# Reordered transfers and matmuls around the GLU projection of a one-core hybrid decoder step

## The chip, the cores and the metric

The kernel runs on one core of one Trainium2 chip. The metric is the device time of one execution in microseconds (us). The core has a matrix engine (TensorE, PE in the profile, with its weight loads as PEld), a vector engine (VectorE, DVE), a scalar engine (ScalarE, ACT), GpSimd (POOL) and SyncE (SP), which here issues nearly all DMAs. The engines run their own instruction streams and meet only at semaphores.

## The reference

The reference computes one inference step of a two-layer decoder trunk, in float32, for 512 prompt tokens and 8 sample sequences of 8 tokens (576 tokens, model width 1024). Layer 0 mixes tokens with a gated delta rule, layer 1 with an S5 state-space model; a mixture of 16 experts (two chosen for each token) follows each. The change lies in layer 1's mixer:

```
u = (h @ w_in)                                   # 576 x 1024, seen as 64 groups of 16 channels
x_re, x_im = einsum('blgc,gpc->blgp', u, bb_re), ... bb_im
st_re, st_im = associative_scan(...)             # complex diagonal recurrence over the tokens
y = einsum(st_re, c_re) - einsum(st_im, c_im) + d_skip * u
y = gelu(y)                                      # 576 x 1024
a, gt = split(y @ w_glu, 2)                      # 1024 x 2048 weights
out = a * sigmoid(gt)
```

and then `x = x + gate * out`, a norm, and the second mixture of experts.

## The kernel before

Activations stay in on-chip memory, channels on partitions: `xT`, `hT`, `yT`, `zT`, each 128 x 8 x 576, where index `k` of 8 is a block of 128 channels. Weights come through `ring`, six slots of 1 MB (128 x 2048 floats). `ring_units()` lists what goes through it in order; unit `n` lies in slot `n % 6`, and `load(n)` on SP waits until unit `n - 6` has been read. That point is in `book["unit_read", n - 6]`, a count of PSUM results of PE (semaphore `acc_full`), which PE's code writes down while the program is built. For layer 1's mixer the units are, in this order, `s5in` 0 to 3 (weights of `w_in`), `bc` 0 and 1 (C and B), `zt` 0 to 3, `lag` 0 to 3, and `glu` 0 to 7 (unit `glu m` has both the `a` and the gate columns of output block m). So `lag 0` takes the slot of `bc 0`, `lag 1` that of `bc 1`, `lag 2` and `lag 3` those of `zt 0` and `zt 1`, `glu 0` and `glu 1` those of `zt 2` and `zt 3`, and `glu 2` to `glu 5` those of `lag 0` to `lag 3`.

The S5 scan runs over chunks of 8 tokens. The work is cut in four quarters q of 16 groups, or eight blocks k = 2q, 2q+1. The steps, with the names that the text below uses:

- `u_block(m)` (PE, L697) makes u; ACT copies it to `zT` (L1507).
- `chunk_rows(q)` (SP, L591 to L602): two stores of u to memory (L596, 288 KB each), a wait for them, eight loads of 72 KB that bring it back with time and channels on partitions (L601, tile `yT`).
- `lags(q)` (PE, L1054): the within-chunk responses, result `K0` to `K3`. DVE copies one to `kpad` in tile `rb` (`lags_out`, L2094 to L2097), SP stores it (`lag_store(q)`, L608, 240 KB) and spreads it into a ring slot (`lag_load(q)`, L617, eight DMAs of 128 KB in runs of 512 B). `kpad` is one buffer: DVE's `lags_out(q)` waits for the store before.
- Four loads of rotation factors into `hT` (L642, 512 KB each, "turns").
- `increments(k)` (PE, L1069), then `entry_states(k)` (DVE, L2108 to L2130; needs the turns of its quarter), then `responses(k)` (PE, L1083 with the lag slot, L1091 with the entry states), result `yg{k}`; ACT applies the GELU (L1533).
- `y_turn(q)` (SP, L621 to L630): eight stores of y to memory (L625, 72 KB each), a wait for them, two loads into `yT` (L629, 288 KB each, semaphore `y_in[q]`).
- GLU: output block m has the results `ga{m}` and `gg{m}`, 16 matmuls each over all 8 k. Before, blocks 0 and 1 are done first and together, quarter by quarter as `y_in[q]` arrives (L1116); blocks 2 to 7 follow as whole projections (L697 with `yT`).

A float32 matmul stands in the trace as two records. SP issues in the order of its code: a wait holds everything behind it. `lags(q)` writes down the reading of `bc 0` in q = 0 alone and that of `bc 1` in every q:

```
for u in range(1 if q else 0, 2):
    book["unit_read", unit_no["bc", 0, u]] = state["n"]
```

Of the kernel before, what the change touches and what calls it, by code (L numbers as in the profile page):

```python
# [28 lines left out]
KD = D // P  # L29
# [3 lines left out]
HT = T // 2  # L33
# [15 lines left out]
NQ = 4  # L49
# [95 lines left out]
def trunk(nc, d, o, book):  # L145
    units = ring_units()
    unit_no = {u: n for n, u in enumerate(units)}
    with ExitStack() as ctx:
# [11 lines left out]
        yT = sb("yT", [P, KD, T])  # L160
# [211 lines left out]
        def filled(name):  # L372

            return use(name) + 1
# [88 lines left out]
        def _(sp):  # L463
# [127 lines left out]
            def chunk_rows(q):  # L591

                for m in (2 * q, 2 * q + 1):
                    sp.wait_ge(act_drained, at(f"read:u{m}"))
                    g = 8 * (m % 2)
                    sp.dma_start(u_rows[q, g:g + 8].rearrange("g c t n -> (g c) (t n)"), zT[:, m, :]).then_inc(  # L596
                        u_stored, 16)
                sp.wait_ge(u_stored, 32 * (q + 1))
                for tau in range(8):
                    k = 16 * (7 - tau)  # L600
                    sp.dma_start(u8[k:k + 16, 16 * q:16 * q + 16, :],  # L601
                                 u_rows[q, :, :, tau, :].rearrange("g c n -> c g n")).then_inc(u_in[q], 16)  # L602

            def lag_store(q):

                sp.wait_ge(lag_zeros_ready, 1)
                sp.wait_ge(dve_drained, at(f"read:K{q}"))
                sp.dma_start(lag_rows[q].rearrange("(k g) c n -> (g c) k n", k=2), kpad).then_inc(lags_stored, 16)  # L608
# [26 lines left out]
            lag_load(0)  # L635
            chunk_rows(2)
            lag_store(1)
            sp.wait_ge(acc_full, filled("u7"))
            sp.wait_ge(turns_stored, 16)
            for q in range(NQ):  # L640
                cols = lambda v: v.rearrange("p (r n) -> p r n", r=2)[:, :, 512 * q:512 * q + 512]
                sp.dma_start(cols(hflat[:, 0:4096]), cols(turn_rows_)).then_inc(turns_in[q], 16)  # L642
                if q == 0:
                    sp.dma_start(s0ri, d["s0ri"]).then_inc(s0ri_in, 16)
                    chunk_rows(3)
            lag_store(2)
            lag_load(1)
            lag_store(3)
            lag_load(2)
            lag_load(3)  # L650
            glu = unit_no["glu", 0, 0]
            y_turn(0)
            y_turn(1)
            load(glu + 0)
            y_turn(2)
            load(glu + 1)
            y_turn(3)
            for u in range(2, 8):
                load(glu + u)
            sp.wait_ge(s5_fin_ready, at("s5fin"))  # L660
            sp.dma_start(o["p_ssm"], fin_p).then_inc(stored, up(stored, by=16))
# [12 lines left out]
        def _(pe):  # L674
# [353 lines left out]
            def s5():  # L1028
                await_input(2)

                def u_block(m):
                    n = unit_no["s5in", 0, m // 2]
                    w = weights(n).rearrange("p (m k c) -> p m k c", m=2, k=KD)
                    project(f"u{m}", w[:, m % 2], hT)
                    book["unit_read", n] = state["n"]

                def z_turn(q):
                    pe.wait_ge(z_ready, at(f"z{q}"))
                    for r in range(2):
                        begin(f"zt{q}_{r}")  # L1040
                        out = flatbuf(f"zt{q}_{r}", 8, P)
                        for i in range(8):
                            mm = pe.transpose(out[:, i, :], Zq[:, r, i].rearrange("p m c -> p (m c)"),
                                              cst[:, IDENT, :])
                        mm.then_inc(acc_full, 1)

                def lags(q):

                    pe.wait_ge(ca_ready, at(f"ca{q}"))
                    pe.wait_ge(b_padded, at("bpad"))  # L1050
                    ps = begin(f"K{q}")
                    for i in range(8):
                        for r in range(2):
                            mm = pe.matmul(ps[32 * (i % 4):32 * (i % 4) + 32, i // 4, 0:P], bpad[:, r, 8 * q + i, :],  # L1054
                                           CA[q][:, i, r, 0:P], start=(r == 0), stop=(r == 1), skip_group_check=True)
                    mm.then_inc(acc_full, 1)
                    for u in range(1 if q else 0, 2):
                        book["unit_read", unit_no["bc", 0, u]] = state["n"]

                def increments(k):  # L1060

                    q = k // 2
                    pe.wait_ge(u_in[q], 16 * 8)
                    pe.wait_ge(act_drained, at(f"read:zt{q}_1"))
                    ps = begin(f"inc{k}")
                    for j in range(4):
                        for r in range(2):
                            for g in range(2):
                                mm = pe.matmul(ps[64 * g:64 * g + 64, r, NCK * j:NCK * j + NCK],  # L1069
                                               ZTq[q][:, r, 4 * (k % 2) + j, 64 * g:64 * g + 64],  # L1070
                                               u8[:, 8 * k + 2 * j + g, :], start=True, stop=True,
                                               skip_group_check=True)
                    mm.then_inc(acc_full, 1)
                    book["unit_read", unit_no["zt", 0, q]] = state["n"]

                def responses(k):

                    q = k // 2
                    weights(unit_no["lag", 0, q])
                    ps = begin(f"yg{k}")  # L1080
                    for j in range(4):
                        for g in range(2):
                            pe.matmul(ps[:, g, NCK * j:NCK * j + NCK], lagm[q][:, 8 * (k % 2) + 2 * j + g, :],  # L1083
                                      u8[:, 8 * k + 2 * j + g, :], start=(j == 0), stop=False, skip_group_check=True)
                    pe.wait_ge(entry_states_ready, at(f"sin{k}"))
                    pe.wait_ge(entry_fixed, at(f"fix{k}"))
                    for j in range(4):
                        for r in range(2):
                            for g in range(2):
                                rows = slice(64 * g, 64 * g + 64)  # L1090
                                mm = pe.matmul(ps[:, g, NCK * j:NCK * j + NCK], CA[q][rows, 4 * (k % 2) + j, r, 16:144],  # L1091
                                               SIN[k][rows, r, j, :], start=False, stop=(r == 1),
                                               skip_group_check=True)
                    mm.then_inc(acc_full, 1)
                    book["unit_read", unit_no["lag", 0, q]] = state["n"]

                for q in range(NQ):
                    u_block(2 * q)
                    u_block(2 * q + 1)
                    z_turn(q)  # L1100
                    if q:
                        lags(q - 1)
                increments(0)
                lags(NQ - 1)
                for k in range(KD):
                    if k < KD - 1:
                        increments(k + 1)
                    responses(k)
                first = [(m, x, begin(f"{('ga', 'gg')[x]}{m}")) for m in range(2) for x in range(2)]
                for q in range(NQ):  # L1110
                    pe.wait_ge(y_in[q], 32)
                    for m, x, ps in first:
                        w = weights(unit_no["glu", 0, m]).rearrange("p (m k c) -> p m k c", m=2, k=KD)
                        for b in range(2):
                            for k in (2 * q, 2 * q + 1):
                                mm = pe.matmul(ps[:, b, 0:HT], w[:, x, k, :], yT[:, k, HT * b:HT * b + HT],  # L1116
                                               start=(k == 0), stop=(k == KD - 1))
                        if q == NQ - 1:
                            mm.then_inc(acc_full, 1)
                for m in range(2):  # L1120
                    book["unit_read", unit_no["glu", 0, m]] = state["n"]
                for m in range(2, KD):
                    n = unit_no["glu", 0, m]
                    w = weights(n).rearrange("p (m k c) -> p m k c", m=2, k=KD)
                    project(f"ga{m}", w[:, 0], yT)
                    project(f"gg{m}", w[:, 1], yT)
                    book["unit_read", n] = state["n"]

            pe.wait_ge(consts_in, book.get("consts", 16))
# [1244 lines left out]
```

## Time and profile before

| | |
|---|---|
| median of 3 runs | 1771.57 us (1770.81 to 1773.27) |
| profiled execution | 1770.81 us, span 1769.1 us |
| PE busy | 1477.8 us, 84% of the span |
| PEld, DVE, ACT, POOL busy | 67%, 41%, 20%, 11% |
| data moved | 300.30 MB, mean 170 GB/s |
| layer 1's mixer on PE | 1148.88 to 1421.86 us of the span |

PE is the engine that is busy through most of the span. The change touches about 230 us of it, from the first `lag_load` at 1194 us to the end of the GLU at 1421.86 us; there the timelines of SP, PE and DVE are read side by side.

### The profile page before, as it was taken

The page shows a single profiled execution, that of the slowest core. Times are in us where ns is not written, and L with a number is a line of the kernel's source. Part 1 is how long each engine was busy: PE and PEld are TensorE (multiplying, and loading weights), DVE is VectorE, ACT ScalarE, POOL GpSimd, SP SyncE. Part 2 cuts the span into 40 slices and gives each one's busy share as a digit, 9 for nine tenths or more (in the row PEclk, how much of TensorE's full clock was granted, in tenths as well). Part 3 has the DMA queues.
Part 4 walks back from the last instruction along what each step waited for, and adds up shares of the span by engine and source line. Part 5 has one row for each costly group of instructions (what it writes and reads, how often), then busy time and mean ns, then how long its engine had stood idle before and what let it go on. Part 6 is the DMA issues. An engine that isn't in the chain of part 4 may idle for free. (4 is left out here: it accounts for less than half of the span.)

```text
span 1769.1 us, 22144 instructions
## 1 busy us (share of the span) xinstructions
PE 1477.8 (84%) x9006; PEld 1182.0 (67%) x9006; DVE 728.4 (41%) x1139; ACT 361.8 (20%) x462; POOL 187.9 (11%) x206
## 2 busy tenths in 40 slices
PE   3899999986889888889469997599889954999954
PEld 2577777765888887267358875477767744788744
DVE  1657775707666540441501111697811141111106
ACT  2344452111212210100301010522000050111102
POOL 0011111102223210300110001101000002000011
PEclk9899999998999995579779999699889986999986
DMA  6555557810000023401169995526952205999833
GB/s 243 216 227 219 231 238 287 345 42 1 1 1 1 1 68 135 143 5 67 60 234 350 351 358 190 214 60 127 160 183 102 72 24 212 356 349 356 301 137 121
DMA packets 97074, 300.30 MB, mean 170 GB/s; under 512 B 25568, under 2 KB 51424, under 8 KB 73184
## 3 DMA queue, kind: packets, MB, share of 16 engines
q1 hardware_dynamic: 91456, 279.22, 45.1%
q0 software_dynamic: 5536, 19.93, 3.2%
q8 instruction: 58, 0.95, 0.2%
q14 instruction: 24, 0.20, 0.0%
HBM read 239.58 MB, written 59.54 MB: 169 GB/s over the span
## 5 line engine op out<-in xcount | busy, mean ns | idle before, releaser
L697 PE MATMUL acc<-hT,ring 128*128 128x288 f32 x1280 | 319.1, 410 | 11.7 <-ACT hT L1237 11.7
L697 PEld LDWEIGHTS acc<-hT,ring 128*128 128x128 f32 x1280 | 242.3, 191 | 94.9 <-issue 18.0
L963 PEld LDWEIGHTS acc<-zT,ring 128*128 128x128 f32 x2176 | 254.7, 196 | 20.2 <-issue 14.3
L963 PE MATMUL acc<-zT,ring 128*128 128x128 f32 x2176 | 255.6, 279 | 4.6 <-ACT zT L1268 2.3
L697 PE MATMUL acc<-yT,ring 128*128 128x288 f32 x640 | 158.3, 411 | 1.8 <-DVE yT L1897 1.8
L697 PEld LDWEIGHTS acc<-yT,ring 128*128 128x128 f32 x640 | 123.2, 193 | 37.0 <-DVE yT L1897 2.6
L971 PE MATMUL acc<-ring,zT 128*128 128x512 f32 x272 | 124.9, 602 | 8.6 <-DVE zT L1987 2.9
L1987 DVE TENSOR_TENSOR zT<-zT,acc 128x256 f32<-128x256 f32 x32 | 13.5, 421 | 250.8 <-ACT zT L1273 250.8
L971 PEld LDWEIGHTS acc<-ring,zT 128*128 128x128 f32 x272 | 48.9, 189 | 64.4 <-issue 62.2
L1992 DVE COPY yT<-acc 128x1024 f32<-128x1024 f32 x32 | 39.2, 1225 | 124.8 <-PE acc L971 124.8
L787 PE MATMUL acc<-ring,hT 128*128 128x128 f32 (+1 forms) x640 | 76.7, 273 | 9.7 <-POOL hT L2217 9.7
L1855 DVE TENSOR_TENSOR ring<-ring,acc 128x512 f32<-128x512 f32 (+1 forms) x94 | 61.7, 669 | 55.6 <-PE acc L787 52.9
L954 PE MATMUL acc<-cst,yT 128*128 128x128 f32 x272 | 37.1, 282 | 51.7 <-DMA yT<-xs 51.7
L787 PEld LDWEIGHTS acc<-ring,hT 128*128 128x128 f32 (+1 forms) x640 | 73.0, 190 | 10.3 <-POOL hT L2217 9.9
L1273 ACT ACTIVATE zT<-acc 128x256 f32<-128x256 f32 x32 | 12.3, 385 | 317.5 <-PE acc L963 317.5
L954 PEld LDWEIGHTS acc<-cst,yT 128*128 128x128 f32 x272 | 32.1, 146 | 53.2 <-issue 50.5
L1720 DVE RECIPROCAL yT<-yT 128x576 f32<-128x576 f32 x16 | 60.0, 3753 | 0.6
L2240 POOL DMA_INDIRECT xs<-big,row_of x20 | 19.1, 957 | 377.0 <-DVE row_of L1965 371.5
L1025 PE MATMUL acc<-cst,big 128*128 128x128 f32 (+1 forms) x80 | 18.0, 405 | 46.2 <-DVE big L2024 46.2
L2217 POOL TENSOR_TENSOR hT<-hT,cst 128x1024 f32<-128x1024 f32 (+1 forms) x17 | 37.6, 2214 | 176.4 <-DVE hT L1794 78.0
L1708 DVE SCALAR_TENSOR_TENSOR big<-yT,extra,big 128x512 f32<-128x512 f32 x72 | 54.1, 752 | 2.6
L2165 DVE TENSOR_TENSOR hT<-acc,extra 128x576 f32<-128x576 f32 x8 | 6.1, 758 | 118.5 <-ACT extra L1541 118.5
(389 smaller groups left out, 1960.8 us busy)
## 6 DMA issues: line engine op xcount, KB each, us to landing
ring<-in_w SPq DMA_DIRECT2D x102, 1024.0 KB, 7.9
ring<-in_w_mod_mix SPq DMA_DIRECT2D x24, 1024.0 KB, 8.9
ring<-in_w_mod_ffn SPq DMA_DIRECT2D x24, 1024.0 KB, 8.2
yT<-xs SPq DMA_DIRECT2D x34, 512.0 KB, 8.6
ring<-in_w_in SPq DMA_DIRECT2D x16, 1024.0 KB, 10.8
ys<-yT SPq DMA_DIRECT2D x32, 512.0 KB, 8.0
xs<-S SPq DMA_DIRECT2D x3, 4096.0 KB, 32.4
ring<-in_glu SPq DMA_DIRECT2D x8, 1024.0 KB, 8.6
```

Of the source, the lines that this page charges most:

```text
L697: mm = pe.matmul(ps[:, b, 0:HT], w[:, k, :], rhs[:, k, HT * b:HT * b + HT], start=(k == 0), stop=(k == KD - 1))
L787: mm = pe.matmul(out[:, h, :], lhsT[:, 4 * b + h, :], rhs[:, 4 * b + h, :], start=True, stop=True, skip_group_check=True)
L954: mm = pe.transpose(xt[:, k, :], x[:, P * k:P * (k + 1)], cst[:, IDENT, :])
L963: mm = pe.matmul(acc[:, H_ACC, x, P * f:P * (f + 1)], wv[:, f, k, :], xt[:, k, :], start=(k == 0), stop=(k == KD - 1), skip_group_check=True)
L971: mm = pe.matmul(y[:, b, :], hd[:, P * f:P * (f + 1)], w2[:, D * f + 512 * b:D * f + 512 * (b + 1)], start=(f == 0), stop=(f == 1))
L1025: mm = pe.transpose(out[:, k, :], otok[t % 2][0:n, P * k:P * (k + 1)], cst[0:n, IDENT, 0:n])
L1708: step(stt(dst, raw[m % 2][:, j:j + SEQ], cw[:, m, j:j + 1], dst, ALU.mult, ALU.add))
L1720: step(dve.reciprocal(ln[(m - 3) % 2], ln[(m - 3) % 2]))
L1855: ins = tt(old, old, bank(name, b, n), ALU.subtract)
L1992: dve.tensor_copy(yc[j], acc[:, Y_ACC + j].rearrange("p b c -> p (b c)")).then_inc(yc_ready, 1)
L2217: tt(um(AB, t, n), um(AT, t, n), bc(cst[0:n, LEV + l, 0:n], 1, H), ALU.mult).then_inc(a_block_ready, up(a_block_ready, f"ab{t}_{l}"))
L2240: pool.indirect_dma_start(xs[:, :], bass.IndirectOffsetOnAxis(ap=row_of[0:n, k, t:t + 1], axis=0), htok[t][0:n, :], None).then_inc(scatter ...
```

## The change

Four things change. On SP, `chunk_rows(3)` comes before the turns instead of after the first of them; `lag_load(1)` moves behind `lag_store(3)`; and `load(glu + 2)`, `load(glu + 3)` and `load(glu + 4)` move in between the `y_turn`s, so that `glu 2`, `3`, `0`, `4`, `1` go out in that order before `y_turn(3)`. On PE, `lags(q)` writes down both `bc` units in every q. And the GLU does block 0 alone as y arrives, k by k, and blocks 1 to 7 as whole projections.

```
             lag_load(0)
             chunk_rows(2)
             lag_store(1)
+            chunk_rows(3)
             sp.wait_ge(acc_full, filled("u7"))
             sp.wait_ge(turns_stored, 16)
             for q in range(NQ):
...
                 if q == 0:
                     sp.dma_start(s0ri, d["s0ri"]).then_inc(s0ri_in, 16)
-                    chunk_rows(3)
             lag_store(2)
-            lag_load(1)
             lag_store(3)
-            lag_load(2)
-            lag_load(3)
+            for q in range(1, NQ):
+                lag_load(q)
             glu = unit_no["glu", 0, 0]
             y_turn(0)
+            load(glu + 2)
             y_turn(1)
+            load(glu + 3)
             load(glu + 0)
             y_turn(2)
+            load(glu + 4)
             load(glu + 1)
             y_turn(3)
-            for u in range(2, 8):
+            for u in (5, 6, 7):
                 load(glu + u)
...
-                    for u in range(1 if q else 0, 2):
+                    for u in range(2):
                         book["unit_read", unit_no["bc", 0, u]] = state["n"]
...
-                first = [(m, x, begin(f"{('ga', 'gg')[x]}{m}")) for m in range(2) for x in range(2)]
-                for q in range(NQ):
-                    pe.wait_ge(y_in[q], 32)
-                    for m, x, ps in first:
-                        w = weights(unit_no["glu", 0, m]).rearrange("p (m k c) -> p m k c", m=2, k=KD)
-                        for b in range(2):
-                            for k in (2 * q, 2 * q + 1):
...
-                for m in range(2, KD):
+                for m in range(KD):
                     n = unit_no["glu", 0, m]
                     w = weights(n).rearrange("p (m k c) -> p m k c", m=2, k=KD)
-                    project(f"ga{m}", w[:, 0], yT)
-                    project(f"gg{m}", w[:, 1], yT)
+                    if m == 0:
+                        pair = begin("ga0"), begin("gg0")
+                        for k in range(KD):
+                            pe.wait_ge(y_in[k // 2], 32)
+                            for x, ps in enumerate(pair):
+                                for b in range(2):
+                                    mm = pe.matmul(ps[:, b, 0:HT], w[:, x, k, :], yT[:, k, HT * b:HT * b + HT],
+                                                   start=(k == 0), stop=(k == KD - 1))
+                                if k == KD - 1:
+                                    mm.then_inc(acc_full, 1)
+                    else:
+                        project(f"ga{m}", w[:, 0], yT)
+                        project(f"gg{m}", w[:, 1], yT)
```

The first place is SP's queue from the third lag store to the first store of y. Tile `s_u` is u in memory, `s_turns` the rotation factors, `s_lags` the lag responses, `s_y` is y in memory. A + row is of the change, a - row of before.

```order
 L608 DMA s_lags<-rb 128x2x240 [waits dve_drained,lag_zeros_ready]
-L642 DMA hT<-s_turns 128x2x512 [waits turns_stored,acc_full]
-L644 DMA hT<-in_s0ri 128x512
-L596 DMA s_u<-zT 128x576 [waits act_drained] x2
-L601 DMA yT<-s_u 16x16x72 [waits u_stored]
-L601 DMA yT<-s_u 16x16x72 x7
-L642 DMA hT<-s_turns 128x2x512 x3
-L608 DMA s_lags<-rb 128x2x240 [waits dve_drained,lag_zeros_ready]
-L617 DMA ring<-s_lags 16x16x128 [waits acc_full,lags_stored]
```

```order
+L596 DMA s_u<-zT 128x576 [waits act_drained] x2
+L601 DMA yT<-s_u 16x16x72 [waits u_stored]
+L601 DMA yT<-s_u 16x16x72 x7
+L643 DMA hT<-s_turns 128x2x512 [waits turns_stored,acc_full]
+L645 DMA hT<-in_s0ri 128x512
+L643 DMA hT<-s_turns 128x2x512 x3
+L608 DMA s_lags<-rb 128x2x240 [waits dve_drained,lag_zeros_ready] x2
+L617 DMA ring<-s_lags 16x16x128 [waits acc_full,lags_stored]
```

The first turns went out ahead of the last `chunk_rows` and now go out behind it; both remaining lag stores now stand ahead of the second `lag_load`. The first `lag_load` stands where it stood, but its wait on `acc_full` now asks for a count of 288 (the count once `K3` is done) where it asked for 276 (`K0`).

The second place is PE at the start of the GLU: first before, where slots 4 and 5 hold `glu 0` and `glu 1`, then the change.

```order
L1116 MATMUL acc<-yT,ring 128x288 [waits act_drained,y_in0,slot4_loaded,dve_drained]
L1116 MATMUL acc<-yT,ring 128x288 x3
L1116 MATMUL acc<-yT,ring 128x288 [waits slot4_loaded]
L1116 MATMUL acc<-yT,ring 128x288 x3
L1116 MATMUL acc<-yT,ring 128x288 [waits slot5_loaded]
L1116 MATMUL acc<-yT,ring 128x288 x3
L1116 MATMUL acc<-yT,ring 128x288 [waits slot5_loaded]
L1116 MATMUL acc<-yT,ring 128x288 x3
L1116 MATMUL acc<-yT,ring 128x288 [waits slot4_loaded,y_in1]
```

```order
L1120 MATMUL acc<-yT,ring 128x288 [waits dve_drained,y_in0,act_drained,slot4_loaded]
L1120 MATMUL acc<-yT,ring 128x288 x3
L1120 MATMUL acc<-yT,ring 128x288 [waits y_in0]
L1120 MATMUL acc<-yT,ring 128x288 x3
L1120 MATMUL acc<-yT,ring 128x288 [waits y_in1]
```

Before, the first quarter of y carries 16 matmuls and the last of its weights is slot 5; now it carries 8 matmuls and slot 4 alone is needed.

## Rows read from the trace of the kernel before

**Rows 1.** Busy time of each engine in two stretches, with PE's clock and DMA

```profile
core 0: us, PE busy (x) PEld busy (x) DVE busy (x) ACT busy (x) POOL busy (x), PEclk, DMA share, GB/s
1160.00:1200.00 40.00, 40.00 (x211) 31.87 (x211) 35.70 (x32) 9.15 (x9) 0.00 (x0) 1.00 0.41 81
...
1280.00:1300.00 20.00, 10.97 (x69) 8.50 (x66) 7.34 (x20) 2.79 (x4) 0.00 (x0) 0.82 0.73 210
```

**Rows 2.** PE in order of time: start us, us, engine, line, operation, records

```profile
1224.70 1.12 PE L1054 MATMUL acc<-big,ring 128*32 128x128 f32 x32
...
1232.36 3.69 PE L1091 MATMUL acc<-zT,big 64*128 64x72 f32 x32 [3.46 <-DVE zT L2130]
1235.98 2.18 PE L1069 MATMUL acc<-yT,ring 128*64 128x72 f32 x32
1242.96 3.66 PE L1083 MATMUL acc<-yT,ring 128*128 128x72 f32 x16 [4.80 <-DVE rb L2097]
...
1287.57 6.62 PE L1116 MATMUL acc<-yT,ring 128*128 128x288 f32 x16 [1.48 <-DMA ring<-in_glu]
1299.81 28.93 PE L1116 MATMUL acc<-yT,ring 128*128 128x288 f32 x112 [5.61 <-DMA ring<-in_glu]
1328.58 93.28 PE L697 MATMUL acc<-yT,ring 128*128 128x288 f32 x384
```

**Rows 3.** SP's issues in order of time, from the first lag load

```profile
1194.17 3.75 SPq L617 DMA_DIRECT2D ring<-s_lags  x8
...
1220.85 0.62 SPq L642 DMA_DIRECT2D hT<-s_turns  x1
...
1222.16 0.89 SPq L596 DMA_DIRECT2D s_u<-zT  x2
1228.46 3.76 SPq L601 DMA_DIRECT2D yT<-s_u  x8
1232.26 1.87 SPq L642 DMA_DIRECT2D hT<-s_turns  x3
...
1235.53 5.63 SPq L617 DMA_DIRECT2D ring<-s_lags  x8
1242.89 0.38 SPq L608 DMA_DIRECT2D s_lags<-rb  x1
1243.37 16.47 SPq L617 DMA_DIRECT2D ring<-s_lags  x16
1259.89 6.69 SPq L625 DMA_DIRECT2D s_y<-big  x8
1269.77 1.91 SPq L629 DMA_DIRECT2D yT<-s_y  x2
1271.72 4.45 SPq L625 DMA_DIRECT2D s_y<-big  x8
1278.09 0.81 SPq L629 DMA_DIRECT2D yT<-s_y  x2
...
1279.42 7.87 SPq L625 DMA_DIRECT2D s_y<-big  x8
1290.25 0.81 SPq L629 DMA_DIRECT2D yT<-s_y  x2
...
1302.53 0.81 SPq L629 DMA_DIRECT2D yT<-s_y  x2
```

**Rows 4.** DVE, the first entry states and the last lag copy

```profile
1226.39 0.69 DVE L2108 TENSOR_TENSOR big<-acc,hT 128x512 f32<-128x512 f32 x1 [1.84 <-DMA hT<-s_turns]
...
1242.02 0.39 DVE L2094 COPY rb<-acc 128x224 f32<-128x224 f32 x1 [9.72 <-DMA s_lags<-rb]
```

**Rows 5.** DMA issues, 1197.9 to 1200 us: line, count, KB each, us to landing

```profile
s_u<-zT SPq DMA_DIRECT2D x1, 288.0 KB, 8.1
```

**Rows 6.** DMA issues, 1234.2 to 1235.45 us and 1302 to 1303.36 us

```profile
s_lags<-rb SPq DMA_DIRECT2D x1, 240.0 KB, 7.7
...
yT<-s_y SPq DMA_DIRECT2D x2, 288.0 KB, 3.0
```

**Rows 7.** Windows: DMA while four GLU loads are in flight, last column GB/s

```profile
1303.40:1315.30 11.90, 11.90 (x51) 9.33 (x50) 0.00 (x0) 0.00 (x0) 0.00 (x0) 1.00 0.95 355
```

More of the change, by code:

```diff
@@ L1108, in s5 @@
                     responses(k)
-                first = [(m, x, begin(f"{('ga', 'gg')[x]}{m}")) for m in range(2) for x in range(2)]
-                for q in range(NQ):
-                    pe.wait_ge(y_in[q], 32)
-                    for m, x, ps in first:
-                        w = weights(unit_no["glu", 0, m]).rearrange("p (m k c) -> p m k c", m=2, k=KD)
-                        for b in range(2):
-                            for k in (2 * q, 2 * q + 1):
[L1116 to L1121, printed above, removed]
-                for m in range(2, KD):
+                for m in range(KD):
                     n = unit_no["glu", 0, m]
                     w = weights(n).rearrange("p (m k c) -> p m k c", m=2, k=KD)
-                    project(f"ga{m}", w[:, 0], yT)
-                    project(f"gg{m}", w[:, 1], yT)
+                    if m == 0:
[11 more added lines that the diff above has]
+                        project(f"gg{m}", w[:, 1], yT)
                     book["unit_read", n] = state["n"]
```

## The prediction

> **What bounds the kernel now.** I read the busy time by stretches first. In 1160 to 1200 us PE is busy for all 40 us, but in 1280 to 1300 us for 10.97 of 20, with DVE and ACT idle as well [rows 1]. So the GLU starts in a stretch that is bound by transfers. Then PE's timeline: the GLU begins at 1287.57 when `glu 0` lands, stops for 5.61 us until `glu 1` lands, and runs without a gap from 1299.81 to 1328.58 + 93.28 = 1421.86 us [rows 2]. Last SP's timeline, as everything that PE waits for here was issued by SP [rows 3]. The reader is to see two things in it. SP issued the first lag load at 1194.17, 30.5 us before PE started the `K3` matmuls at 1224.70 [rows 2, 3]. And from the second lag load at 1235.53 to the last load of y at 1302.53 SP is one chain: lag loads, then four rounds of storing y and loading it back.
>
> **Part 1, the wait of the first lag load.** `lags(q)` now writes down `bc 0` as read in every q, so the last one, q = 3, counts: `lag_load(0)`, in its old place in SP's queue, waits for `K3` instead of `K0`. `K3` ends at 1224.70 + 1.12 = 1225.8 [rows 2]. Nothing ahead of `K3` on PE, DVE or ACT depends on what SP issues after this wait, so it keeps its time: it needs quarter 3's factors, which DVE makes before it copies `K2`, and the u of quarters 0 and 1 is stored and loaded before the wait. Behind SP's wait stand `chunk_rows(2)`, `lag_store(1)`, `chunk_rows(3)`, the turns and everything after. Their time from there:
>
> - eight issues of `lag_load(0)` 3.75 [rows 3]: 1229.6.
> - `chunk_rows(2)`: two stores, whose data are long ready, 0.89 [rows 3]. They lie behind the lag load, as the store issued at 1197.96 did, which took 8.1 to land [rows 5]; last issued near 1230.1, landed 1238.2. Eight loads 3.76: 1242.0.
> - `lag_store(1)`, 0.4 as the one at 1242.89 [rows 3]: 1242.4.
> - `chunk_rows(3)`: 0.89 for the stores, then to landing 1228.46 - (1222.16 + 0.89) = 5.4, then 3.76 [rows 3]: 1252.5.
>
> The turns are thus issued at 1252.5 instead of 1220.85, 31.6 us later. `entry_states(0)` starts when they land, at 1226.39 before [rows 4], so at 1258.0, and ends at 1263.9 as it took until 1232.3 (PE's L1091 starts on it at 1232.36 [rows 2]).
>
> **Part 2, the order of the lag stores and loads.** Before, DVE waited 9.72 us after `entry_states(0)` for the store of `K2` before it could copy `K3` [rows 4]. `lag_store(2)` is now issued at 1252.5 + 0.6 + 0.6 + 1.9 = 1255.6 (turns, the entry load, three turns) and lands 7.7 later [rows 6], at 1263.3: that wait is gone, since `entry_states(0)` ends after it. DVE copies `K3` by 1264.8, `lag_store(3)` 0.4, and `lag_load(1)` starts at 1265.3 instead of 1235.53 [rows 3]: 29.8 us later. The two stores of lags ahead of it cost nothing more. Loads 1 and 2 take 5.63 and about 5.5: 1276.4. `lag_load(3)` waits until `increments(3)` has read `zt 1`. PE needs two L1091 of 3.69, two L1069 of 2.18 and an L1083 of 3.66 after `entry_states(0)` [rows 2]: 1263.9 + 15.4 = 1279.3. Those rows are at the low clock; at the high one it would be 2 to 4 us earlier. Then about 5.3 of issue: `y_turn(0)` starts at 1284.7 instead of 1259.89 [rows 3], 24.8 us later. Some 5 of the 29.8 us come back because SP waits less between the lag loads.
>
> The scan itself is shifted as much, but stays ahead of SP: with five more entry states at 5.9 us after 1279.3 it ends near 1309, while `y_turn(3)` begins near 1325 by the next part.
>
> **Part 3, three GLU loads between the rounds of y.** Before, a round with no GLU load ahead took 1278.09 - 1271.72 = 6.4 from its first store to its load, the round behind one 1 MB load 1290.25 - 1279.42 = 10.8 [rows 3], so one load costs 4.4. For a second one I take 1 MB at 355 GB/s [rows 7], 3.0. Now `y_turn(1)` lies behind one load (`glu 2`), `y_turn(2)` behind two (`glu 3`, `glu 0`), `y_turn(3)` behind two (`glu 4`, `glu 1`). From 1284.7: round 0 is 9.9 + 1.9 as before, `glu 2` 0.5: 1297.0. Round 1 10.8 + 0.8, two loads 1.0: 1309.6. Round 2 13.8 + 0.8, two loads 1.0: 1325.2. Round 3 13.8: its loads of y start at 1339.0 instead of 1302.53 [rows 3], and the last, issued 0.4 later, lands after 3.0 [rows 6], at 1342.4. The bounds of this part: nothing for every added load (its transfer beside SP's waits), which gives 1328 at a shift of 24.8 plus 3; and 4.4 for every second load too, 1345.
>
> **Part 4, the GLU on PE.** The number of matmuls is the same, 8 blocks x 32 = 256, or 512 records. Before, all of them stood behind 1287.57. Now block 0's last quarter, 16 records, and blocks 1 to 7, 448 records, stand behind the last y: 464 x (93.28 / 384 = 0.243) = 112.7. The start of such a run is at the low clock: the 16 records at 1287.57 took 6.62 for 3.9, and the 112 at 1299.81 took 28.93 for 27.2 [rows 2], so 1.7 to 4.4 is to be added; I take 2.8. The GLU ends at 1342.4 + 112.7 + 2.8 = 1457.9. What it needs by then is there: `glu 1`, issued before 1325.2, is needed at 1347. The last three loads follow at 1340, `glu 6` once block 0 is done near 1347, and are needed from 1410 on. The 5.61 us of waiting for `glu 1` [rows 2] is gone, but the wait for y takes its place. Had only this part been made, the last y would land at 1302.96 + 3.0 = 1306 and the GLU would end at 1306 + 115.5 = 1421.5, as before: this part alone is worth nothing.
>
> **Sum.** 1457.9 - 1421.86 = +36.0. What follows (norm, router, experts) starts from the end of the GLU and its own first weights are loaded during the GLU, as before. The profiled execution took 1770.81 us, so 1806.8; the median lies 0.8 above that execution, and I say 1807.
>
> **Rivals.**
> - *The added GLU loads cost the rounds of y nothing*, since SP's waits in a round leave the DMA engines free. Against it: the 10.8 beside 6.4 [rows 3]. For it: 1280 to 1300 us has a DMA share of 0.73, not 1 [rows 1]. Then the last y lands at about 1306 + 24.8, less up to 3 if PE's scan runs at the high clock, and the time is 1793 to 1796. The Trainium skill ("DMA: Bandwidth & Descriptors", Rules for kernel authors) advises to issue a DMA early and wait for it late, so that its fixed cost is hidden; by it the three earlier loads are free or better, and this rival holds. The trace of before speaks against it here, with 10.8 against 6.4 us, since every round is itself a round trip in the same queue.
> - *The hold at `K3` is made up.* SP waited about 8 us for u7 before the turns anyway, and the order of stores is better. If the scan caught up to within 5 us, only part 3's loads (about 10) and a part of the shift remained: +5 to +15, near 1781. Against it: DVE's entry states are at one in 5.9 us without a gap, and nothing shortens them.
> - *Faster.* Block 0 needs one weight unit, not two, and PE's start at 1287.57 no longer runs into the 5.61 us wait and loses 2.7 to the low clock [rows 2]: -8.3, 1762.5. The place is PE between `glu 0` and the last y; it decides if the last y lands by about 1298, that is if SP's rounds of y start 8 us earlier than 1259.89, since the result of `yg1` was there before. It needs the first lag load not to be held.
> - *More contention*: the rounds of y and the GLU loads stretch each other, beyond 1815.
>
> **How the numbers follow.** Forecast (1799 to 1815) 0.72; free GLU loads 0.14; made up 0.05; faster 0.03; contention 0.06. The prediction is 1807. The range, 1793 to 1817, takes in the first rival and the upper bounds of parts 1 and 3. A measurement of this kernel can tell about 0.2% (3.5 us) from no change: faster 0.03, same 0.03, slower 0.94.
>
> **What would show it.** SP's first lag load near 1226 us instead of 1194, and before it a wait of some 30 us for PE's L1054; turns near 1252; the first entry states near 1258, and no long DVE wait for the lag store; the first store of y near 1285; rounds of y of about 11, 14 and 14 us; PE's GLU waiting for the loads of y, with the last quarter starting near 1342 and no gap after. Wrong would be: `lag_load(0)` still at 1194; the last load of y before 1330; a GLU wait for a weight unit.

## The result and the profile after

The changed kernel takes 1802.47 us (median of 4 runs, 1799.13 to 1806.53) against 1772.13 us of the kernel before in the same session: ratio 1.0178, 95% interval 1.0163 to 1.0193, so 29 to 34 us slower. Its profiled execution took 1806.05 us with a span of 1804.3 us, 35.2 us more than the span before.

PE's timeline of the changed kernel, to be laid beside [rows 2] (start us, us, engine, line, operation, records, and in brackets the wait before):

```profile
1225.22 1.12 PE L1056 MATMUL acc<-big,ring 128*32 128x128 f32 x32
...
1246.89 3.66 PE L1085 MATMUL acc<-yT,ring 128*128 128x72 f32 x16 [19.39 <-DVE rb L2097]
1262.12 3.69 PE L1093 MATMUL acc<-zT,big 64*128 64x72 f32 x32 [11.57 <-DVE zT L2130]
...
1320.31 13.72 PE L1120 MATMUL acc<-yT,ring 128*128 128x288 f32 x48 [5.31 <-DMA ring<-in_glu]
1339.78 6.46 PE L1120 MATMUL acc<-yT,ring 128*128 128x288 f32 x16 [5.75 <-DMA yT<-s_y]
1346.08 108.80 PE L699 MATMUL acc<-yT,ring 128*128 128x288 f32 x448
```

The reader is to see that `K3` (L1056) stands where it stood, at 1225.22 against 1224.70. Right behind it PE now idles 19.39 and 11.57 us for the scan's start. The GLU ends at 1346.08 + 108.80 = 1454.88 us, 33.0 us later than before, and the last wait ahead of it is the one for y.

SP's issues of the changed kernel, beside [rows 3]:

```profile
1226.46 3.75 SPq L617 DMA_DIRECT2D ring<-s_lags  x8
1230.25 0.92 SPq L596 DMA_DIRECT2D s_u<-zT  x2
1239.11 3.75 SPq L601 DMA_DIRECT2D yT<-s_u  x8
...
1243.40 0.96 SPq L596 DMA_DIRECT2D s_u<-zT  x2
1247.23 3.76 SPq L601 DMA_DIRECT2D yT<-s_u  x8
1251.08 0.62 SPq L643 DMA_DIRECT2D hT<-s_turns  x1
...
1263.49 20.24 SPq L617 DMA_DIRECT2D ring<-s_lags  x24
1283.78 8.60 SPq L625 DMA_DIRECT2D s_y<-big  x8
1296.08 0.82 SPq L629 DMA_DIRECT2D yT<-s_y  x2
...
1297.44 7.50 SPq L625 DMA_DIRECT2D s_y<-big  x8
1308.84 0.81 SPq L629 DMA_DIRECT2D yT<-s_y  x2
...
1310.64 8.82 SPq L625 DMA_DIRECT2D s_y<-big  x8
1323.04 0.81 SPq L629 DMA_DIRECT2D yT<-s_y  x2
...
1324.85 7.47 SPq L625 DMA_DIRECT2D s_y<-big  x8
1336.11 0.81 SPq L629 DMA_DIRECT2D yT<-s_y  x2
```

The first lag load went from 1194.17 to 1226.46, the turns from 1220.85 to 1251.08, the first store of y from 1259.89 to 1283.78, the last load of y from 1302.53 to 1336.11. SP's waits name the cause of the first step (engine, line, for whom, us in total, times, longest):

```profile
SPq L614 <- PE acc L1056: 34.3, 1, 34.3
```

### The profile page after: what moved, and what is told of

Same layout as the page of the kernel before. It is cut to its first block, busy times and chain, and to the rows that moved or that the text cites. A ratio compares the mean times of both kernels' runs of the same rounds, so it can differ in the third digit from the quotient of the medians.

```text
span 1804.3 us, 22141 instructions
## 1 busy us (share of the span) xinstructions
PE 1487.1 (82%) x9006; PEld 1190.0 (66%) x9006; DVE 727.5 (40%) x1139; ACT 361.6 (20%) x462; POOL 188.7 (10%) x206
## 4 chain that ended last, share of the span: by engine, by line
PE 44%; DVE 6%; DMA 5%; SPq 3%; ACT 3%; issue 3%; POOL 1%; POOLq 0%; DVEq 0%; ACTq 0%
PE acc L965 14%; PE acc L699 13%; PE acc L973 7%; PE acc L885 2%; SPq L625 1%; PE acc L719 1%; DMA s_y<-big 1%; SPq L617 1%; DMA yT<-xs 1%; ACT hT L1237 1%; POOL xs L2240 1%; PE acc L710 1%; PE acc L1185 1%; DVE rb L1569 1%; PE acc L905 1%
## 5 line engine op out<-in xcount | busy, mean ns | idle before, releaser
L699 PE MATMUL acc<-yT,ring 128*128 128x288 f32 x704 | 173.9, 411 | 1.8 <-DVE yT L1897 1.8
L699 PEld LDWEIGHTS acc<-yT,ring 128*128 128x128 f32 x704 | 135.4, 193 | 40.4 <-DVE yT L1897 2.6
L1273 ACT ACTIVATE zT<-acc 128x256 f32<-128x256 f32 x32 | 12.3, 384 | 318.1 <-PE acc L965 318.1
## 6 DMA issues: line engine op xcount, KB each, us to landing
ring<-in_w_in SPq DMA_DIRECT2D x16, 1024.0 KB, 10.8
```

The lines of the kernel that those rows point to most:

```text
L699: mm = pe.matmul(ps[:, b, 0:HT], w[:, k, :], rhs[:, k, HT * b:HT * b + HT], start=(k == 0), stop=(k == KD - 1))
```

## The experiments

All ratios are against the kernel before, timed in the same session. Executions differ by some microseconds before and behind layer 1's mixer, so the profiles are compared by one length: from the first matmul of u (PE, L697 with `hT`) to the end of the GLU. It was 1421.86 - 1148.88 = 273.0 us before and 1454.88 - 1149.29 = 305.6 us after. Each length is of one execution, and the kernel before alone ran between 1765.1 and 1777.3 us, so differences of a few microseconds in this column say little without the timed ratio beside them.

| kernel | mixer, us | against before | timed ratio (95%) |
|---|---|---|---|
| before | 273.0 | | |
| changed | 305.6 | +32.6 | 1.0178 (1.0163 to 1.0193) |
| one line of the hold alone | 292.8 | +19.8 | 1.0128 (1.0097 to 1.0158) |
| changed without that line | 285.0 | +12.0 | 1.0093 (1.0064 to 1.0122) |
| GLU loads alone | 279.1 | +6.1 | 1.0062 (1.0044 to 1.0080) |
| PE's GLU code alone | 269.9 | -3.1 | 0.9988 (0.9969 to 1.0007) |
| order of stores alone | 275.8 | +2.9 | 1.0032 (1.0017 to 1.0046) |
| changed with the old GLU loads | 298.6 | +25.6 | 1.0163 (1.0136 to 1.0190) |
| hold until K1 | 275.6 | +2.6 | 1.0021 (1.0006 to 1.0037) |
| joint blocks reordered | 266.0 | -7.0 | 0.9993 (0.9976 to 1.0010) |
| changed, joint blocks reordered | 294.8 | +21.8 | 1.0138 (1.0117 to 1.0159) |
| both GLU loads early | 272.1 | -0.9 | 0.9994 (0.9979 to 1.0008) |
| lag store early | 265.7 | -7.3 | 0.9952 (0.9936 to 0.9969) |
| the last one and the two reorderings | 272.1 | -0.9 | 0.9961 (0.9945 to 0.9976) |

**The hold alone.** The kernel before with one line of the change:

```
-                    for u in range(1 if q else 0, 2):
+                    for u in range(2):
```

> The kernel before with one line of the change: both bc units are written down as read in every q, so the first lag load waits for K3. Theory (SP held at K3, everything behind it later): turns issued near 1242 instead of 1220.85, first store of y near 1281 instead of 1260, rounds of y as long as before, so +21 us: 1793. Rival 1 (the hold is harmless by itself, the slack of SP before the turns takes it up; the loss comes from the order of stores and loads): +0 to +5. Rival 2 (the hold counts in full, 31 us): 1803.

Measured: 1793.02 us against 1771.78, +0.97 to +1.58%. SP's issues of this kernel:

```profile
1226.96 3.75 SPq L617 DMA_DIRECT2D ring<-s_lags  x8
...
1243.63 0.62 SPq L642 DMA_DIRECT2D hT<-s_turns  x1
...
1281.69 5.89 SPq L625 DMA_DIRECT2D s_y<-big  x8
...
1321.44 0.81 SPq L629 DMA_DIRECT2D yT<-s_y  x2
```

The turns went out at 1243.6 and the first store of y at 1281.7, as the theory had it (1242 and 1281). Both rivals fall: the line is not harmless, and the hold does not count in full. The path into the GLU was another than expected, though. PE's timeline of this kernel:

```profile
1315.53 34.00 PE L1116 MATMUL acc<-yT,ring 128*128 128x288 f32 x128 [1.11 <-ACT big L1533]
```

PE waited there for the last GELU and neither for y nor for a weight unit: it entered the GLU 165.7 us into the mixer instead of 138.7, 27 us later, and the gap of [rows 2] was gone, which gave 7 us back.

**The change without the hold.**

```
-                    for u in range(2):
+                    for u in range(1 if q else 0, 2):
```

> The changed kernel with that one line as before, so the first lag load waits for K0 again. Theory: first store of y at 1262 to 1264, rounds of y as in the changed kernel (56 us from the first store to the last quarter's matmuls), so +12 against before: 1784, and 18 to 21 us less than the changed kernel. Rival (line harmless): as the changed kernel, 1802.

Measured: 1785.61 us. The first lag load was issued at 1192.64, the first store of y at 1260.00. What is left, +12.0 us in the mixer, goes with the last loads of y, issued at 1314.04 instead of 1302.53, which is 12.7 us later into the mixer.

**How long a hold must be.** `bc 0` counts as read at `K1`:

```
-                    for u in range(1 if q else 0, 2):
+                    for u in range(1 if q > 1 else 0, 2):
```

> The kernel before with bc 0 written down as read in q = 0 and q = 1, so the first lag load waits for K1 (1205) instead of K0 or K3. Theory (a hold counts only for what it exceeds the slack that SP has before the turns): turns near 1222 instead of 1220.85, +1 us, no difference that can be measured: 1773. Rival (each microsecond of hold counts): 11 us, 1783.

Measured: 1774.37 us against 1771.51, +0.06 to +0.37%: slower by a little, where no measurable difference was expected. SP waited 13.6 us there, and the turns went out 1218.74 - 1145.82 = 72.9 us after the first matmul of u, against 1220.85 - 1148.88 = 72.0 before. The first lag load came 10.8 us later into the mixer than before, and SP's slack ahead of the turns took up all but 0.9 us of it. In the kernel with the hold alone it came 31.8 us later and the turns 21.8 us later (1243.63 - 1149.84 = 93.8), so the slack took up 10 us again. What the 2.6 us in the mixer and the timed loss come from is not shown; the scan ran slower in this execution (below).

**GLU loads alone.** The loads of `glu 2`, `3`, `0`, `4`, `1` between the rounds, in the kernel before:

```
             y_turn(0)
+            load(glu + 2)
             y_turn(1)
+            load(glu + 3)
             load(glu + 0)
             y_turn(2)
+            load(glu + 4)
             load(glu + 1)
             y_turn(3)
-            for u in range(2, 8):
+            for u in (5, 6, 7):
```

> The kernel before with the GLU loads in the changed order alone (glu 2, 3, 0, 4, 1 between the rounds of y). Theory (loads stretch the rounds and bring glu 0 and glu 1 later): last y lands near 1316 instead of 1306, glu 0 near 1296 and glu 1 near 1309; PE's two joint blocks wait for glu 1, +9 us: 1781. Rival (loads issued early are free): +0, 1772, or less.

Measured: 1782.18 us against 1771.78. PE's timeline of its GLU:

```profile
1286.24 6.59 PE L1119 MATMUL acc<-yT,ring 128*128 128x288 f32 x16 [1.87 <-DMA ring<-in_glu]
1300.45 29.60 PE L1119 MATMUL acc<-yT,ring 128*128 128x288 f32 x112 [7.62 <-DMA ring<-in_glu]
```

This execution began the mixer 4.8 us earlier than the one before, so both rows are later than in [rows 2], and the wait for `glu 1` grew from 5.61 to 7.62 us. Loads issued early are not free here. This execution took 1773.54 us, the shortest of ten, so its +6.1 us in the mixer lies below the timed 0.62%.

**The old loads in the changed kernel.** The same edit the other way round.

> The changed kernel with the GLU loads where they were before (glu 0 before y_turn(2), glu 1 before y_turn(3), the rest after). Theory: the first store of y stays near 1284, the rounds are shorter by the loads taken out, the last y lands near 1333 instead of 1340: -7 against the changed kernel, 1795. Rival (the added loads are free): 1802.

Measured: 1798.59 us, and 7.0 us less in the mixer than the changed kernel; the last load of y was issued at 1329.02 instead of 1336.11. The timed ratios, 1.0163 and 1.0178, have overlapping intervals: the profile shows the gain, the times don't tell it from none.

**PE's GLU code alone**, the whole PE part of the diff in the kernel before:

> The kernel before with the GLU's PE code alone (block 0 alone as y arrives, then whole projections). Theory: the wait for glu 1 (5.6 us) is replaced by one for the last y at 1306, the end stays within 1 us: 1772. Rival (the wait for the second weight unit is what costs): -8, 1764.

Measured: 1767.35 us against 1771.78, ratio not told from 1. Its own term was 0 and the profile has -3.1: PE entered the GLU later, at 1291.01, and then waited for nothing. `glu 1` was issued at 1288.03 and landed 5.3 us later, long before block 1 began at 1308.21, and the last loads of y were issued at 1297.53 instead of 1302.53, before PE needed them. The wait for the last y that was forecast is thus not in this execution; it stands where y is late, as in the changed kernel.

**The order of stores alone**, with `chunk_rows(3)` ahead of the turns and the lag loads behind both stores, as in the first part of the diff:

> The kernel before with SP's order of u rows, turns, lag stores and lag loads of the change, and nothing else. Theory: the turns go out 7 to 8 us later (near 1228), as chunk_rows(3) must wait for u7 and its round trip first, but DVE's wait for the lag store shrinks, so the first store of y is 3 us later: +3, 1775. Rival (the order is better, the store of K2 is earlier relative to the turns): -3. Rival (the 7.5 us go through in full): 1779.

Measured: 1776.32 us against 1771.51, +0.17 to +0.46%. The turns went out at 1226.47 and the first store of y at 1258.55, which is 111.5 us into the mixer against 111.0 before. In full the turns were 1226.47 - 1147.04 - 72.0 = 7.4 us later; that is given back where DVE no longer waits for the store of `K2`. The first round of y then took 1270.56 - 1258.55 = 12.0 us instead of 9.9.

**PE's order of the two joint blocks.** Before, each quarter of y went through block 0 and block 1. Here block 0 takes three quarters first:

```
-                for q in range(NQ):
+                for q, b0 in ((0, 0), (1, 0), (2, 0), (0, 1), (1, 1), (2, 1), (3, 0), (3, 1)):
                     pe.wait_ge(y_in[q], 32)
-                    for m, x, ps in first:
+                    for m, x, ps in first[2 * b0:2 * b0 + 2]:
```

> The kernel before with another order in the two joint GLU blocks: block 0 takes quarters 0 to 2 of y, then block 1 quarters 0 to 2, then both quarter 3. Theory (both waits, for glu 1 and for the last y, then lie under matmuls): PE has no gap from 1287.6, end near 1415.5 instead of 1421.9, -6 us: 1766. Rival (quarter 2 of y or the clock takes the gain): 0 to -2.

Measured: 1768.58 against 1771.51, 0.9976 to 1.0010. PE's timeline of this kernel:

```profile
1287.02 33.74 PE L1116 MATMUL acc<-yT,ring 128*128 128x288 f32 x128 [1.69 <-DMA ring<-in_glu]
1320.59 93.28 PE L697 MATMUL acc<-yT,ring 128*128 128x288 f32 x384
```

In the profiled execution the gap is gone and the mixer is 7.0 us shorter, as expected. That execution was the shortest of the ten, at 1763.90 us; over the ten runs no gain can be told from none. The trace of the kernel with the hold until K1 suggests why; that the same happens in the executions of the kernel before that were not profiled is an inference. PE's GLU in it:

```profile
1294.65 33.62 PE L1116 MATMUL acc<-yT,ring 128*128 128x288 f32 x128 [1.14 <-ACT big L1533]
1328.11 93.28 PE L697 MATMUL acc<-yT,ring 128*128 128x288 f32 x384
```

It has the old order of the joint blocks and no gap either: the scan ended 7 us later (10 us later into the mixer), so PE came to the GLU when `glu 1` was there. Its first GELUs on ACT:

```profile
1251.34 0.65 ACT L1533 ACTIVATE big<-acc 128x576 f32<-128x576 f32 x1 [16.61 <-PE acc L1091]
1260.70 0.65 ACT L1533 ACTIVATE big<-acc 128x576 f32<-128x576 f32 x1 [8.71 <-PE acc L1091]
1270.06 0.65 ACT L1533 ACTIVATE big<-acc 128x576 f32<-128x576 f32 x1 [8.71 <-PE acc L1091]
1276.07 0.65 ACT L1533 ACTIVATE big<-acc 128x576 f32<-128x576 f32 x1 [5.36 <-DMA s_y<-big]
```

And those of the kernel before, from the second on:

```profile
1252.50 0.65 ACT L1533 ACTIVATE big<-acc 128x576 f32<-128x576 f32 x1 [15.69 <-PE acc L1091]
1258.79 0.66 ACT L1533 ACTIVATE big<-acc 128x576 f32<-128x576 f32 x1 [5.64 <-PE acc L1091]
1263.82 0.66 ACT L1533 ACTIVATE big<-acc 128x576 f32<-128x576 f32 x1 [4.37 <-PE acc L1091]
```

In the first the steps are 9.4, 9.4 and 6.0 us, in the second 6.3 and 5.0. The granted clock in 1240 to 1290 us was 0.67 and 0.82.

**The same order of PE in the changed kernel:**

> The changed kernel with the two joint GLU blocks of the kernel before back on PE, in the order block 0 quarters 0 to 2, block 1 quarters 0 to 2, then both quarter 3. Theory (PE's wait for the last y is on the path, and glu 1 lands near 1334, before the last y at 1340): 5 to 6 us of block 1 go into the wait, -5 against the changed kernel: 1797. Rival (the order of PE is worth nothing here): 1802.

Measured: 1796.05 us, ratio 1.0138 against 1.0178 of the changed kernel, and 10.8 us less in the mixer. PE's timeline:

```profile
1316.96 13.27 PE L1118 MATMUL acc<-yT,ring 128*128 128x288 f32 x48 [11.34 <-DMA ring<-in_glu]
1330.78 19.64 PE L1118 MATMUL acc<-yT,ring 128*128 128x288 f32 x80 [0.55 <-DMA ring<-in_glu]
```

Block 1 now runs where the changed kernel waited for the last y. The last load of y was issued at 1333.39, 2.1 us earlier into the mixer than in the changed kernel, so some 9 of the 10.8 us are PE's order, more than the 5 to 6 expected. The wait for y that PE's new code brings is real, where y is late.

**Both GLU loads ahead of the third round**, in the kernel before:

```
             load(glu + 0)
+            load(glu + 1)
             y_turn(2)
-            load(glu + 1)
```

> The kernel before with glu 1 loaded right behind glu 0, both before y_turn(2). Theory (a load ahead of a round costs the round 3 to 4 us, but the next round is freed of it; glu 1 lands by 1291): PE's gap of 5.6 us goes, the last y stays near 1305: -5 to -7 where PE is ready by 1287, nothing in executions in which the scan ends later, so 1767 to 1770. Rival: the two loads delay the second round and the gap comes back before quarter 2: 1772.

Measured: 1771.22 against 1772.19, no difference. Its profile is again one with a late scan: PE enters the GLU at 1294.81 with no wait for a weight unit. Its time does not tell the theory from the rival, since it ran in the condition in which both expect nothing. SP's rounds do bear out one step of the theory: the third round, behind two loads, took 12.4 us instead of 10.8 and the fourth, behind none, 6.4 instead of 11.0.

**The store of K2's lags early.** DVE's wait of 9.72 us [rows 4] is taken away by issuing that store between the stores and the loads of `chunk_rows(3)`:

```
-            def chunk_rows(q):
+            def chunk_rows(q, between=lambda: None):
...
+                between()
                 sp.wait_ge(u_stored, 32 * (q + 1))
...
-                    chunk_rows(3)
-            lag_store(2)
+                    chunk_rows(3, lambda: lag_store(2))
```

> The kernel before with the store of K2's lags between the stores and the loads of chunk_rows(3), 9.6 us earlier in SP's queue. Theory (DVE's wait of 9.7 us for that store is what delays the scan, and the scan what delays the first GLU load): second entry states near 1233 instead of 1243, first store of y 5 to 7 us earlier, -5: 1766. Rival (the lag loads at about 127 GB/s are the bound, not the scan): 0 to -2.

Measured: 1764.66 us (1759.89 to 1765.92) against 1772.19, 0.9936 to 0.9969: some 8 us faster, and the lowest median of all kernels here. DVE's timeline: the copies of `K2` and `K3` and the entry states behind them.

```profile
1226.56 0.69 DVE L2108 TENSOR_TENSOR big<-acc,hT 128x512 f32<-128x512 f32 x1 [1.86 <-DMA hT<-s_turns]
1232.57 0.39 DVE L2094 COPY rb<-acc 128x224 f32<-128x224 f32 x1
1233.40 0.69 DVE L2108 TENSOR_TENSOR big<-acc,hT 128x512 f32<-128x512 f32 x1
...
1260.90 0.69 DVE L2108 TENSOR_TENSOR big<-acc,hT 128x512 f32<-128x512 f32 x1 [9.95 <-PE acc L1069]
```

The wait is gone (1232.57 instead of 1242.02), but a new one of 9.95 us stands ahead of `entry_states(4)`, as PE itself waits 8.0 us for the second lag load. So the scan ends where it did (PE enters the GLU at 1287.66 instead of 1287.57), and the mechanism of the theory fails in its second half. The gain lies on SP: `glu 1` is issued at 1285.27 instead of 1291.11 and the last load of y at 1294.15 instead of 1302.53, so PE runs the two joint blocks in 33.87 us without a gap, where [rows 2] has 6.62, 5.61 and 28.93. The first store of y was only 2.7 us earlier (1257.20), not 5 to 7. The rest came from four shorter rounds, 37.0 us from the first store to the last load instead of 42.6, and why they were shorter is not shown. The time thus met the theory's number by another way, and the rival is right in that a lag load, and not DVE, now holds the scan.

**All three together:**

> The kernel before with the early store of K2's lags, glu 1 behind glu 0, and PE's order of the two joint blocks by quarters 0 to 2 each. Theory: the gains of the scan (5 to 6) and of the gap (3 to 7) add up: -9 to -12, 1760 to 1763. Rival (one bound under all of them, the transfers of lags and y): -3 to -5.

Measured: 1765.83 us, 0.9945 to 0.9976, no better than the early store alone. The rival is nearer. Its profiled execution had a slow scan (PE enters the GLU at 1292.83), so the two reorderings had no gap to fill. The edits also disturb each other. SP's waits between 1270 and 1290 us of this kernel (engine, line, for whom, us in total, times, longest):

```profile
SPq L487 <- PE acc L1069: 8.7, 1, 8.7
```

SP was earlier and the scan slower, so the load of `glu 1` came to its turn before `increments(7)` had read `zt 3` in its slot, and its wait held the third round: that began at 1283.42, where it began at 1276.16 with the early store alone. In this execution y was still in time; what the wait costs in others, no run isolates.

## Why the prediction was right, and where it was not

The time lies in the range, and the sign and the main mechanism (a held queue, then PE waiting for the last y) held. Single terms and two of the named signs did not. The sum, +36.0, is 3 us above the +33.0 of the profiled GLU end and 4.5 us above 0.0178 x 1772 = 31.5 of the timed runs.

*Part 1, the hold.* The first lag load at 1226.46 (forecast 1225.9), `chunk_rows(2)` back at 1239.11 (1238.2), turns at 1251.08 (1252.5). The term that was off is the landing of `chunk_rows(3)`'s stores: 1247.23 - (1243.40 + 0.96) = 2.9 us where 5.4 was taken. The 5.4 came from a row in which a 512 KB and a 256 KB transfer were ahead; in the change they are behind. The single edit gave +19.8 us in the mixer, so this line is the largest part of the loss.

*Part 2.* DVE's row of the changed kernel for the copy of `K3`:

```profile
1262.16 0.39 DVE L2094 COPY rb<-acc 128x224 f32<-128x224 f32 x1
```

It has no wait before it, where [rows 4] has 9.72. But the prediction also named "no long DVE wait for the lag store" as a sign, and there is one, for the store of `K1`, which stands behind SP's hold. DVE at the copy of `K2` and at the first entry states:

```profile
1245.95 0.39 DVE L2094 COPY rb<-acc 128x224 f32<-128x224 f32 x1 [22.47 <-DMA s_lags<-rb]
...
1256.15 0.69 DVE L2108 TENSOR_TENSOR big<-acc,hT 128x512 f32<-128x512 f32 x1 [9.41 <-DMA hT<-s_turns]
```

It cost nothing by itself, as DVE then waited 9.41 us more for the turns, at 1256.15 where 1258.0 was forecast. Second lag load 1263.49 (1265.3), first store of y 1283.78 (1284.7): +23.9 against +24.8.

*Part 3, the loads between the rounds: this step was mis-sized.* From first store to load the rounds took 12.3, 11.4, 12.4 and 11.3 us, where 9.9, 10.8, 13.8 and 13.8 were forecast. The changed kernel with the old loads tells the single loads apart: its rounds took 12.4, 6.7, 9.8 and 11.4 us. So the first load ahead of a round cost 4.7 us where 4.4 was taken. A second one cost 2.6 us in the third round and nothing in the fourth (-0.2), where the prediction took 3.0 for each. Against the same rounds of the kernel before, a second load cost -0.7 and 1.6 us with the GLU loads alone and 1.6 us with both GLU loads early. It costs about 1 us, then, and differs between rounds and executions; the 3.0 us was the transfer time of 1 MB alone.

The first round was 2.4 us longer than forecast: three lag loads are issued back to back ahead of it, and with the order of stores alone it was 12.0 us too, while the hold alone left it at 1291.30 - 1281.69 = 9.6. This error and that of the second loads have opposite signs and partly cancel, which is luck: the sum of the four rounds came out at 47.4 instead of 48.3, and with the issues between them 52.3 us passed from the first store of y to its last load instead of 54.3. That is 2.0 of the 3 us by which the sum was too large; 0.9 is part 2's. That the loads together cost something stands: with the old loads the last y was 7 us earlier.

On this hung the first rival, and with it the rule of the Trainium skill ("DMA: Bandwidth & Descriptors", Rules for kernel authors) to issue a DMA early. The trace does not agree with it in this queue: the GLU loads alone cost 0.44 to 0.80%, though a second load of a pair came near to free.

*Part 4.* From 1339.78 to 1454.88 PE took 115.1 us, forecast 115.5. The prediction named a GLU wait for a weight unit as a sign of being wrong, and there was one: 5.31 us for `glu 0`, since that load now goes out behind `glu 3` and lands at 1320. The prediction checked `glu 1` and not `glu 0`. It cost nothing, as 5.75 us of waiting for y follow.

*The scan* was forecast to end near 1309; ACT's last GELU came at 1315.10, as PE stayed long at its low clock (granted 0.57 in 1240 to 1290 us) and DVE had to wait for it twice (3.92 and 3.45 us). It was still ahead of SP's last round at 1324.85, so nothing changed.

*Behind the GLU* nothing was forecast. The spans leave 349.4 us there after and 347.2 before. Since the timed difference is below the 35.2 us of the two spans, I read this as a difference between executions; that is an argument, no run isolates it.

*Do the parts add up?* Timed alone they give 1.28 + 0.62 + 0.32 - 0.12 = 2.1%, together 1.78%, and the intervals are as wide as the difference. Without the hold the other three give 0.93%, alone 0.82%. In the mixer lengths, which are of one execution each, the four give 19.8 + 6.1 + 2.9 - 3.1 = 25.7 of 32.6 us. One reason may be PE's GLU code, which lost nothing alone but waits for y in the changed kernel; no run has the changed kernel with PE's GLU code exactly as before.

## What to carry to other kernels

A bookkeeping line that only moves the point at which a buffer counts as free can be the most expensive line of a change: look up which wait takes its value, then everything that stands behind that wait in the issuing queue. Price a hold by what it exceeds the slack of the queue, not by its length. And where a stage has several waits that end within some microseconds of each other, a gap seen in one profile may be gone in the next execution; time the removal, and look for the wait that feeds all of them.

## What the runs showed of the hardware

The part of the scan that alternates PE and DVE is paced by PE's granted clock, and that differs between executions of nearly the same code. One group of 32 records of L1091 takes 2.01 us at a granted clock of 1.00 (1266.8 to 1268.6 us before) and 3.69 us at 0.50 (1248.8 to 1252.2 us), and the rounds are 5.9 us apart while DVE sets the pace and 9.4 us while PE does. In the traces the granted clock of 1240 to 1290 us was 0.82 for the kernel before, 0.70 with PE's GLU code alone, 0.67 with the hold until K1 and 0.57 after the change, in which PE had idled 19.39 and 11.57 us just before. The kernel before ran between 1765.1 and 1777.3 us over the sessions. That the clock makes this spread is plausible from the two traces with a gap and without, but no run isolates it.

A store of 288 KB behind eight lag loads landed 8.1 us after its issue before and 8.2 us after the change; behind eight loads of u and a lag store it took 3.2 us. All three are of one size, so here what was ahead in the queue set the price.
